# A hybrid decoder layer on eight cores: other buffers, rates and engines for its split stages

## The diff under test

- **Ring.** From K0 to UB the slabs use four raw slots instead of six. As the list loads modulations up to two slabs past the one that held the slot, it now asks for those of slab n-2 after slab n (before: n-4).
- **Modulation slots.** Three new ones: slot 10 in the memory of `hmo` (from the head to K1+6), slots 11 and 12 in the memory of raw slots 4 and 5 (K0 to K1+4). The three late slots start with the modulations of CB+7 instead of CB+5. So there are eight in the head, seven from K0, ten from CB+7 until K1+6, seven again in UB.
- **Rates.** K0 takes 22 modulations (19 before), CB 25 as before, K1 27 (26). The last one is taken at OB+20 instead of OB+24.
- **Own columns.** ACT's copies into `hmo` in the head go, with the waits on them. DVE writes `hmo` at UB+1 as one sum of `hmH` and `hmL` (`join_own`), which PE waits for ahead of QB.
- **Shifted copies.** They move from DVE at K1+1 to ACT, one tile (two copies) at each of K1+1 to K1+4.
- **Absolute value.** ACT writes |b| beside b (`ACT.Abs` from PSUM, two instructions) and takes exp of it with scale -1; DVE's `decay_logs` goes.
- **Pairs.** Slabs from QB on (before: from FB on) go two to a load; the stream is laid out for it, and PE waits at even slabs only. A pair waits for the slot of its odd slab.

```diff
-    turns = ((K0, [*range(RAW_IN)]), (QB, [*range(RAW_Q)]), (OB, [*range(10, RAW_OUT), *range(10)]),
+    turns = ((0, [*range(RAW_IN)]), (K0, [*range(4)]), (QB, [*range(RAW_Q)]), (OB, [*range(10, RAW_OUT), *range(10)]),
...
-MOD_RATE = {K0 + 3: 1, K0 + 4: 2, K0 + 5: 2, K0 + 6: 2, CB + 4: 4, K1 + 2: 4, K1 + 5: 4}
+MOD_RATE = {K0 + 3: 2, K0 + 4: 2, CB + 4: 4, K1 + 2: 4, K1 + 4: 4, K1 + 6: 4}
...
-MOD_KEPT, MOD_EARLY, MOD_LATE = (0, 1, 2, 3), (4, 5, 6), (7, 8, 9)
-MOD_SLOTS = 10
+MOD_KEPT, MOD_EARLY, MOD_LATE, MOD_OWN, MOD_RAW = (0, 1, 2, 3), (4, 5, 6), (7, 8, 9), (10,), (11, 12)
+MOD_SLOTS = 13
...
-        order = MOD_KEPT + (MOD_EARLY if m < MOD_HEAD else MOD_LATE if CB + 5 <= at < QB else ())
+        order = MOD_KEPT
+        if m < MOD_HEAD:
+            order += MOD_EARLY + MOD_OWN
+        elif at < UB - 1:
+            order += (MOD_OWN + MOD_RAW if at >= K0 else ()) + (MOD_LATE if at >= CB + 7 else ())
+        elif at < QB:
+            order += MOD_LATE
...
+        modw.append(at("modw10", [P, W], F32, own_base))
+        modw += [at(f"modw{i}", [P, W], F32, raw_base + (4 + n) * 4 * KB) for n, i in enumerate(MOD_RAW)]
...
                     sp.wait_ge(*raw_free(before))
+                    if s >= QB and slot in (4, 5):
+                        sp.wait_ge(mod_steps, mods_through(MOD_RAW))
...
-                if s < FB:
+                if s < QB:
                     sp.dma_start(raw[slot][:, :], wstream[s * P:(s + 1) * P, :]).then_inc(raw_landed[slot], 16)
...
+                elif slot in MOD_RAW:
+                    sp.wait_ge(*raw_free(10 + MOD_RAW.index(slot)))
...
-                if n < FB or n % 2:
+                if n < QB or n % 2:
                     load_slab(n)
...
-            pe.wait_ge(own_copied, KD)
+            pe.wait_ge(*after("own_joined", 1))
             for k in range(KD):
-                w = raw_ready(QB + k)
+                w = pair_ready(QB + k)
...
+            def shift_compression_input(c):
+
+                for a in range(2):
+                    ins = A(xs[64:128, c // 2, 2 * (c % 2) + a, 0:S - 1], ps[a * 64:(a + 1) * 64, c, 1:S], ACT.Copy)
+                ins.then_inc(blocks["c"][1], 1)
...
-                        ins = A(bb[0][:, f, :], ps[:, 5 + f, :], ACT.Identity, bias=vec[:, V_GKB + f:V_GKB + f + 1])
+                        A(bb[0][:, f, :], ps[:, 5 + f, :], ACT.Identity, bias=vec[:, V_GKB + f:V_GKB + f + 1])
+                        ins = A(ee[0][:, f, :], ps[:, 5 + f, :], ACT.Abs, bias=vec[:, V_GKB + f:V_GKB + f + 1])
...
-                    own(A(ee[1][:, :, :], ee[0][:, :, :], ACT.Exp))
+                    own(A(ee[1][:, :, :], ee[0][:, :, :], ACT.Exp, scale=-1.0))
...
-                act.wait_ge(hm_full, k + 1)
-                A(hmo[:, k, :], xT[:, k, S - OWN:S], ACT.Copy).then_inc(own_copied, 1)
...
-            def decay_logs():
-
-                dve.wait_ge(*after("gl_in", 1))
-                STT(out=ee[0][:, :, :], in0=bb[0][:, :, :], scalar=-1.0, in1=bb[0][:, :, :], op0=ALU.mult,
-                    op1=ALU.min).then_inc(*stage("gl_z"))
...
+            def join_own():
+
+                dve.wait_ge(mod_steps, mods_through(MOD_OWN))
+                TT(hmo[:, :, :], hmH[:, :, S - OWN:S].bitcast(F32), hmL[:, :, S - OWN:S].bitcast(F32),
+                   ALU.add).then_inc(*stage("own_joined"))
...
             def key_square_mean():
+                dve.wait_ge(mod_steps, mods_through(MOD_LATE))
...
-    stream[FB:] = stream[FB:].reshape(-1, 2, P, W).transpose(0, 2, 1, 3).reshape(SLABS - FB, P, W)
+    stream[QB:] = stream[QB:].reshape(-1, 2, P, W).transpose(0, 2, 1, 3).reshape(SLABS - QB, P, W)
```

More of the change, by code:

```diff
@@ L90 @@
 RAW_RING = ring_table()
-assert FB % 2 == 0 and all(RAW_RING[s + 1][0] == RAW_RING[s][0] + 1 for s in range(FB, SLABS, 2))
+assert QB % 2 == 0 and all(RAW_RING[s + 1][0] == RAW_RING[s][0] + 1 for s in range(QB, SLABS, 2))
 def split_slot(s):
@@ L141, with mods_through @@
 MOD_RING = mod_table()
+def mods_through(slots):
+    return 1 + max(m for m in range(MODS) if MOD_RING[m][0] in slots)
 def mod_place(m):
@@ L193 @@
     "dve": (
-        ("var_ready", 1), ("gl_z", 1), ("gl_e", 1), ("gl_levels", 1), ("gl_kd", 1), ("lev_ready", 1),
-        ("att_ready", 1), ("st_ready", 1), ("og_var", 1), ("xs_zeroed", 1), ("xs_shift", 4), ("bd_zeroed", 1),
+        ("var_ready", 1), ("gl_e", 1), ("gl_levels", 1), ("gl_kd", 1), ("lev_ready", 1),
+        ("att_ready", 1), ("st_ready", 1), ("og_var", 1), ("xs_zeroed", 1), ("own_joined", 1), ("bd_zeroed", 1),
         ("k_var", 1), ("kn_ready", 2), ("c_var", 1), ("kc_normed", 1), ("nq_var", 1),
@@ L233, in layer_kernel @@
         silu_c = at("silu_c", [P, D])
+        own_base = place[0]
         hmo = at("hmo", [P, KD, OWN])
@@ L856, in _ @@
                 token_slab(K1 + j, j, "kv1", 4)
-            tile_free("c", 3)
-            pe.wait_ge(*after("xs_shift", 4))
+            tile_free("c", 4)
             for j in range(KD // 2):
@@ L875, in _ @@
             for j in range(KD // 2):
-                w = raw_ready(GB + j)
+                w = pair_ready(GB + j)
                 for kk in range(2):
@@ L892, in _ @@
                     s = OB + 2 * k + half
-                    w = raw_ready(s)
+                    w = pair_ready(s)
                     ins = halves(half, mix[:, k, :], w, U, k == 0, k == KD - 1)
@@ L968, in save_compression_input @@
                         ins = A(xs[0:64, c // 2, 2 * (c % 2) + a, 0:S], ps[a * 64:(a + 1) * 64, c, :], ACT.Copy)
-                    ins.then_inc(blocks["c"][1], 1)
+                ins.then_inc(blocks["c"][1], 1)
+            def shift_compression_input(c):
+                for a in range(2):
+                    ins = A(xs[64:128, c // 2, 2 * (c % 2) + a, 0:S - 1], ps[a * 64:(a + 1) * 64, c, 1:S], ACT.Copy)
+                ins.then_inc(blocks["c"][1], 1)
             def compress_hidden(v):
@@ L1056, in beside @@
                 elif s == K0 + 2:
-                    act.wait_ge(*after("gl_z", 1))
-                    own(A(ee[1][:, :, :], ee[0][:, :, :], ACT.Exp))
+                    act.wait_ge(*after("gl_in", 1))
+                    own(A(ee[1][:, :, :], ee[0][:, :, :], ACT.Exp, scale=-1.0))
                     A(ee[1][:, :, :], ee[1][:, :, :], ACT.Ln, bias=1.0).then_inc(*stage("gl_ln"))
@@ L1081, in beside @@
                     save_compression_input()
+                elif K1 < s < K1 + 5:
+                    shift_compression_input(s - K1 - 1)
                 elif s == UB - 1:
@@ L1315, in gla_norm @@
                 V.memset(xs[64:128, :, :, S - 1:S], 0.0).then_inc(*stage("xs_zeroed"))
[L1317 to L1323, removed]
+            def join_own():
+                dve.wait_ge(mod_steps, mods_through(MOD_OWN))
+                TT(hmo[:, :, :], hmH[:, :, S - OWN:S].bitcast(F32), hmL[:, :, S - OWN:S].bitcast(F32),
+                   ALU.add).then_inc(*stage("own_joined"))
             def gather_blocks(v):
-                dve.wait_ge(blocks["c"][1], 4)
-                dve.wait_ge(*after("xs_shift", 4))
+                dve.wait_ge(blocks["c"][1], 5)
                 if v:
@@ L1487, in beside @@
                 at_slab = {
-                    K0 + 2: decay_logs, K0 + 3: decay_sums, K0 + 6: weigh_own, CB + 1: collect_levels,
-                    CB + 3: save_state, CB + 6: gla_square_mean, K1 - 1: gla_norm, K1 + 1: shift_compression_input,
+                    K0 + 3: decay_sums, K0 + 6: weigh_own, CB + 1: collect_levels,
+                    CB + 3: save_state, CB + 6: gla_square_mean, K1 - 1: gla_norm, UB + 1: join_own,
                     QB + 3: key_square_mean, QB + 6: key_norm, QB + 11: compressed_square,
```

6 lines of the change are left out of this document (2 added, 4 removed).

## The computation

```
mod  = silu(c) @ w_mod + b_mod            # 2048 -> 6 x 2048: shift, scale, gate for both sub-layers
hmix = rms_norm(x) * (1 + sc_a) + sh_a
proj = hmix @ w_in                        # pool | GLA q k v gate low-rank | NSA q, three K/V pairs, gates
pool = windows of 2, 4, 8, 16 tokens, minus the token, mixed per group
log_a = log_sigmoid(low @ w_gk_up + b_gk) / 16          # GLA decay
gla  = gated linear attention with decay log_a, chunks of 64, normed, times silu(gate)
nsa  = compressed + selected + sliding attention, 16 heads, ALiBi distances, sigmoid gates
x    = x + g_a * (concat(pool, gla, nsa) @ w_out)
hf   = rms_norm(x) * (1 + sc_f) + sh_f
x    = x + g_f * ((silu(gate) * up) @ w_ffn_out)        # gate, up = hf @ w_ffn_in, 5632 wide
```

## Where the time went without the edit

| | us |
|---|---|
| median of 2 runs (range) | 951.38 (950.91 to 951.85) |
| profiled execution, its own time | 949.17 |
| its span on the slowest core (core 4) | 947.4 |
| spans of the eight cores | 934.3 to 947.4 |
| busy in the span: PE / DVE / ACT / POOL | 666.9 / 411.8 / 175.2 / 16.9 |

### Its profile

The page is one execution under the profiler, slowest core; times in us unless marked ns, Lnnn a source line. Parts: engine busy times, 40 slices in busy tenths (PEclk is TensorE's granted clock), DMA queues, the critical chain, the costliest instruction groups (busy, mean ns, idle before and its releaser), DMA issues.

```text
span 947.4 us, 7778 instructions; the slowest of 8 cores (934.3 to 947.4 us)
## 1 busy us (share of the span) xinstructions
PE 666.9 (70%) x2922; PEld 345.7 (36%) x2922; DVE 411.8 (43%) x760; ACT 175.2 (18%) x296; POOL 16.9 (2%) x18
## 2 busy tenths in 40 slices
PE   3577779999998766326888289666666666666665
PEld 1445456778886533124334142111111111111111
DVE  3699997898679773563787410000000000000001
ACT  5323234530141220103443001000000000000000
POOL 0000001000000000001120000000000000000000
PEclk9999999997999988658899679999999999999999
DMA  9999999979899999999999999999999999999994
GB/s 279 344 320 339 326 334 321 322 233 285 256 329 331 333 325 338 328 333 306 285 346 330 343 346 332 340 348 341 334 346 347 328 346 348 345 322 349 345 343 167
DMA packets 64118, 305.81 MB, mean 323 GB/s; under 512 B 7121, under 2 KB 7377, under 8 KB 46161
## 3 DMA queue, kind: packets, MB, share of 16 engines
q1 hardware_dynamic: 64082, 305.33, 96.6%
HBM read 304.78 MB, written 0.52 MB: 322 GB/s over the span
## 4 chain that ended last, share of the span: by engine, by line
DMA 67%; PE 13%; DVE 12%; issue 4%; SPq 3%; ACT 1%; DVEq 0%; ACTq 0%
DMA pair<-in_wstream 38%; DMA modw<-in_mstream 27%; DVE modw L1221 6%; PE ps L505 5%; PE ps L493 4%; SPq L391 2%; DMA w1s<-in_w 2%; PE ps L589 1%; DVE wlo L1206 1%; PE ps L556 1%; SPq L402 1%; PE ps L909 1%; DVE xs L1322 1%; DVE xT L1535 0%; DVE hmL L1521 0%
## 5 line engine op out<-in xcount | busy, mean ns | idle before, releaser
L493 PE MATMUL ps<-pair,u_own 128*64 128x512 f32 x704 | 171.1, 615 | 85.7 <-DMA pair<-in_wstream 82.9
L1484 DVE TENSOR_TENSOR hT<-gs,ps 128x256 f32<-128x256 f32 x11 | 4.6, 420 | 362.1 <-ACT gs L1026 362.1
L1221 DVE CUSTOM_DVE_ANT_0 modw<-modw,silu_c,vec 128x1024 f32<-128x1024 f32 x96 | 121.8, 1281 | 67.0 <-DMA modw<-in_mstream 66.2
L1221 DVE CUSTOM_DVE_ANT_0 modw<-modw,silu_c,msum 128x1024 f32<-128x1024 f32 x96 | 122.5, 1281 | 39.8 <-DMA modw<-in_mstream 39.4
L493 PEld LDWEIGHTS ps<-pair,u_own 128*64 128x64 f32 x704 | 45.3, 139 | 209.6 <-DMA pair<-in_wstream 146.1
L493 PE MATMUL ps<-pair,hT 128*64 128x512 f32 x352 | 86.3, 611 | 41.4 <-DMA pair<-in_wstream 41.4
L505 PE MATMUL ps<-whi,hmH 128*128 128x512 f32 x208 | 88.0, 423 | 17.8 <-DVE wlo L1206 17.8
L505 PE MATMUL ps<-wlo,hmH 128*128 128x512 f32 x208 | 83.9, 404 | 0.0
L505 PE MATMUL ps<-whi,hmL 128*128 128x512 f32 x208 | 83.9, 403 | 0.0
L505 PE MATMUL ps<-hmH,whi 128*128 128x512 f32 x96 | 42.0, 437 | 36.6 <-DVE hmL L1521 36.6
L1021 ACT ACTIVATE gu_tok<-ps 128x512 f32<-128x512 f32 x11 | 6.6, 597 | 328.3 <-PE ps L493 328.3
(11 more groups left out here) (224 smaller groups left out, 562.5 us busy)
## 6 DMA issues: line engine op xcount, KB each, us to landing
pair<-in_wstream SPq DMA_DIRECT2D x132, 1024.0 KB, 33.3
modw<-in_mstream SPq DMA_DIRECT2D x192, 512.0 KB, 11.4
raw<-in_wstream SPq DMA_DIRECT2D x104, 512.0 KB, 12.0
xT<-in_xt SPq DMA_DIRECT2D x4, 1024.0 KB, 13.6
w1s<-in_w SPq DMA_DIRECT2D x4, 1024.0 KB, 17.3
tab<-in_tabs SPq DMA_DIRECT2D x1, 900.0 KB, 5.9
narrow_w<-in_narrow SPq DMA_DIRECT2D x1, 512.0 KB, 21.9
x1T<-in_x_own SPq DMA_DIRECT2D x1, 512.0 KB, 12.6
```

What stands on the lines that cost most here:

```text
L493: ins = mm(ps[a * OWN:(a + 1) * OWN, bank, 0:cols], x, w[:, a * cols:(a + 1) * cols], start=first, stop=last)
L1221: V.tensor_tensor_reduce(out=w, in0=w, in1=silu_c[:, half * W:(half + 1) * W], scale=1.0, scalar=msum[:, column] if half else vec[:, V_B + ...
```

## A guess before measuring

DMA bytes at the queue's rate, plus losses where nothing was asked for, bound the kernel. Terms 12.8 + 5.6 + 2 = 20.4 us took the median of 951.38 to 931; range 922 to 946, the forecast's own 924 to 938.

## On the chip

New time over old: 0.986, so faster.

The changed kernel takes 936.76 us (median of 11 runs, 933.82 to 944.4) against 951.46 for the kernel before in the same runs (10, 945.79 to 957.03). The ratio, taken from the means of the runs (937.4 and 950.9), is 0.986, 95% interval 0.983 to 0.989, so 13.5 us or 1.4% faster; the medians lie 14.7 apart. The forecast was 931, a gain of 20.4, so 5.8 us too fast as a median and 6.9 by the ratio. The sign and the range hold; one term of the sum did not come at all, and the largest came by other parts of the change than the sum names. The profiled execution took 936.0 us by its own time, 13.2 less than the profiled one before. Its slowest core is now core 6.

A forecast was written before the change was run, and what follows sets the result against it.

The forecast's parts named there:

- The bound: Whole kernel: DMA bytes at the queue's rate, plus losses where nothing is asked for, 17.1 us in 185 to 272.
- Slots and ring: Split stages, 185 to 272 us: more loads queued ahead bridge SP's waits for slots; gain 12.8 us, bounds 5 and 17.1.
- Rates: More modulations in K0 and K1, last one done at OB+20: worth nothing by itself, but feeds the fill of 425 to 470.
- 425 to 470: Where SP waits for slab slots: five modulations issued earlier fill a 6.3 us hole; gain 5.6, bounds -4 and 6.3.
- Pairs: 56 slabs go as 28 loads of 1 MB at a higher rate; gain taken as 2 us, bounds 0 and 2.3.
- Shifted copies, absolute value, own columns: Work moved between DVE and ACT in K1, the decay stage, head and UB: off the path or DMA-bound, counted 0.
- A: Rival: DVE frees the slots and sets the pace, more slots only shift blocks; gain 10.8 us, 940.6; chance 0.17.
- B: Rival: from QB to OB loads wait for two releases, holes at 425 and 455 grow 4 us; 940.6; chance 0.11.
- C: Rival: four slab slots starve PE, which waits on low parts through CB and K1; slower, 965 us; chance 0.06.
- D: Rival: new slots come free too late, so the holes don't move and only pairs count; 949 us; chance 0.04.
- The signs: Changed profile: 185 to 211 at 320 GB/s, 211 to 255 about 305, SP's wait under 7 us, UB 11-15 earlier.

## Afterwards

### Why the prediction was right, and where it was wrong

**The bound** was right. DMA is the limit, what is regained in the split stages is kept, and the loss filled there (11.3 us by the mean of the cores) is most of the gain.

**Slots and ring, 12.8:** nearly right for the stages, wrong in what it was put down to. Taking slots and ring back costs 7.1 us, taking the rates back 4.5. (The parts taken back one by one, 7.1, 4.5, 3.6 for the pairs and 1.6 for the moves, add up to 16.8 against 15.3 for the whole.) Their working treated the number of slots as the only limit: it filled 185 to 211 as it said (250 to 313 GB/s by the mean of the cores), but from 211 on, at the clocks near 0.8 of the later traces, the tiles that the table puts ahead of CB+1 decide.

**Rates, 0 "by itself":** the step that failed in kind. I asked whether DVE had room for four tiles more, and not what DVE does without them: it runs into a wait for PE (6.1 to 7.4 us over the cores with the old rates), with SP's slots behind it. The trace that I read could not tell: no core has that wait in it, and the changed kernel's first trace has 1.1 us at most. It stands in the traces with a lower clock, and there the 4.5 us were measured; what the rates are worth at the clock of the first traces is not shown.

**425 to 470, 5.6:** the step that failed in size, and most of the miss of 6.9 us. The loss went from 3.9 us (425 to 470 before) to 2.5 (420 to 465 after) in the first traces and from 3.6 to 3.7 in the second: next to nothing. The five tiles "to move inside the hole" can't, since the hole follows from DVE's wait for tiles ahead of the query norm, which the change left where it was. The forecast read the hole's end (PE waiting for DVE) and did not follow why DVE was late. And it took core 4 for all: 6.3 by the earlier trace rows, 5.4 in the window of the table, where the mean of the cores is 3.7.

**Pairs, 2:** 3.6 measured, within the error; 1.3 of it is the rate from 347 to 420 and 2.0 the hole from 420 to 465. An estimate of 56 us followed from the fixed cost of about 2.0 us per load, which the Trainium skill states for loads issued by GpSimd (DMA: Bandwidth & Descriptors, Anatomy of one DMA — SWDGE (gpsimd) path); here SP issues them and they queue behind each other, and the measurement decides against that size.

**Shifted copies, absolute value, own columns, 0:** 1.6 us for the first two is not told from 0, and the own columns were not taken back alone. Their instructions took what the rows foretold. ACT's shifted copies, its absolute values and DVE's sum, on core 6:

```profile
L990 ACT ACTIVATE xs<-ps 64x511 f32<-64x511 f32 x8 | 4.7, 592 | 0.1
...
L1069 ACT ACTIVATE ee<-ps,vec 128x512 f32<-128x512 f32 x2 | 1.4, 690 | 0.0
```

```profile
L1336 DVE TENSOR_TENSOR hmo<-hmH,hmL 128x1024 f32<-128x1024 f32 x1 | 1.2, 1216 | 0.0
```

**The rivals.** A (DVE sets the pace) was half right: SP's waits on DVE stayed, but the loss did not. B fell: without pairs the hole grows. The rule behind it, that smaller pieces may start sooner where DMA engines are generally idle (the Trainium skill, Perfetto Trace Analysis, DMA Optimizations), would have had single loads ahead; here the engines were busy 0.89 of 420 to 465 on core 3 with single loads, and the runs have them behind. C fell: PE runs without a wait for low parts from 272 to the end of K1. In UB it waits for them, but it did so before (11.5 us on core 6 from 321 to 352); from 270 to 350 on core 6 as changed:

```profile
PE ps L522 <- DVE wlo L1228: 4.9, 5, 1.6
```

What the rival feared is seen on ACT: from 162 to 330 on core 4 its high parts wait 58.6 us for slab loads, 4.3 before. PE had slack for that up to the end of K1.

D fell, with 11.3 us of hole filled.

**The signs.** Right: 211 to 255 (320 as the mean, 305 foretold), no PE wait in K1, no high part held up so that PE stood. Just short: 313, not 320, in 185 to 211. Wrong: SP's longest wait (10.7, not under 7), the share of 1.00 after 425 (0.89 on core 6), and UB's end: its last matmul ends 6.0 us earlier as the mean of the cores (349.8 to 343.8), not 11 to 15. What fits is that PE had no gap up to 272 before, and so could not run ahead by what DMA regained.

### What to carry to other kernels

Where one queue issues all loads and an engine's work frees the slots, look for the points at which that engine itself waits for another, in traces at more than one granted clock: here the wait is missing in one execution and stands on all eight cores of the next. Here slots let the queue outlast such a stop, tiles placed ahead of the point shortened it, and four tiles placed behind it gave nothing that could be told. Follow each hole back through all of its links before you price a fill, and price it over all cores: here the row of the slowest core overstated it, 5.4 us against a mean of 3.7.

### What the runs showed of the hardware

The same program had a mean granted clock of 1.00, 1.00 and 0.91 from 162 to 255 in one execution and 0.89, 0.86 and 0.81 in another, with PE busy throughout in both, and the program, which DMA bounds, lost 7.7 us more in its split stages in the second (24.5 against 16.8). The two profiled spans differ by 12.7 us, 947.4 and 960.1, so this loss does not tell all of that.

Tiles of 1.28 us on DVE, three taken away in K0 and one in K1 from an engine that is busy 36 of 44 us in the earlier trace rows, made the program 4.5 us slower at clocks of 0.81 to 0.84 from 211 to 255.
